# Matrix tiles that take tokens ahead of their norm in the second feed-forward and in block 2, with the angle tables made earlier

## The edit

The factor 1/rms of a token is the same for all features, so it can be put on a product's result instead of on its input. (1) The first three pairs of input tiles of the second feed-forward (gate and up, j 0 to 2; `RAW`) read `raw`: tokens times gain and (1 + scale), without the norm, with two more columns that hold the shift, so a tile's matmuls have 258 columns and column 256 of the result is the shift's part. `raw` is made in the loop of the mixer's last output tiles. VectorE multiplies the 256 columns by the factor behind the product; the shift's part goes in as the bias of Silu and as the scalar of the gating. The sum of squares comes behind the first tile, and norm, shift and split of the slices run while the other five tiles are multiplied. (2) The first five tiles of block 2 (`qi`, `ki`, `ck`; `UNSCALED`) read `raw2`, made slice by slice behind the feed-forward's output tiles, and VectorE takes them out of PSUM with the factor, instead of a copy by ScalarE. Their two sums of squares come behind the first tile. (3) The angle tables are made by VectorE and ScalarE during the feed-forward's output tiles; in block 2's order the two `ck` tiles go ahead of `wi`, and the steps `tab` with the fillers around them are gone, so the first `choose` comes behind one filler after `ki` instead of nine after `wi`, and the fillers left over go later. `angles` itself is moved and not changed.

```diff
@@ -111,6 +111,10 @@
 
 
 JOINT = 3
+RAW = 3
+BMID = {3: ("qi", 1), 6: ("ki", 0)}
+AMID = {1: ("up", 0), 4: ("gate", 1), 7: ("up", 1)}
+UNSCALED = ("qi", "ki", "ck")
 GROUPS = (range(0, 3), range(3, 6), range(6, 8))
 
 
@@ -153,8 +157,8 @@
 
 def second_order():
 
-    out = [("proj", "qi", 0), ("proj", "qi", 1), ("proj", "ki", 0), ("wi",)]
-    fillers = [("proj", "ck", j) for j in range(2)] + [("proj", "q2", j) for j in range(4)]
+    out = [("proj", "qi", 0), ("proj", "qi", 1), ("proj", "ki", 0), ("proj", "ck", 0), ("proj", "ck", 1), ("wi",)]
+    fillers = [("proj", "q2", j) for j in range(4)]
     fillers += [("proj", "vA", j) for j in range(4)] + [("proj", "u", j) for j in range(4)]
     fillers += [("proj", "g", j) for j in range(16)]
 
@@ -162,15 +166,7 @@
         if fillers:
             out.append(fillers.pop(0))
 
-    for p in range(4):
-        out.append(("tab", p))
-        fill()
-    fill()
-    fill()
-    out.extend([("rope2", "qi", 0), ("rope2", "qi", 1)])
-    fill()
-    fill()
-    out.append(("rope2", "ki", 0))
+    out.extend([("rope2", "qi", 0), ("rope2", "qi", 1), ("rope2", "ki", 0)])
     fill()
     for r in range(10):
         out.append(("choose", 0, r))
@@ -346,6 +342,11 @@
         hs = sb("hs", [128, 128])
         MX = [Hp(4 + k, 256, 512) for k in range(4)] + [Hp(k, 256, 512) for k in range(4)]
         cvw = C("conv")
+
+
+        raw = [AR[:, 5632 * n + 3568:5632 * n + 5632].rearrange("p (k c) -> p k c", k=8) for n in range(2)]
+        shc = small[:, 0:8]
+        raw2 = [Hp(k, 256, 512) for k in range(8)]
 
 
         uT = AA[:, 0:1024].rearrange("p (j t) -> p j t", j=4)
@@ -574,7 +575,13 @@
                     Ar = AR[:, :].rearrange("p (h k t) -> p h k t", h=2, k=len(js))
                     for j in js:
                         for w in ("gate", "up"):
-                            project((st_, w, j), [Hp(k, 0, N) for k in range(8)], N, lambda k: dv.at(st_, "h", k))
+                            if st_ == "f2" and j < RAW:
+                                project((st_, w, j), [(raw[0][:, k, :], raw[1][:, k, :]) for k in range(8)], 258,
+                                        lambda k: dv.at("mo", "raw", k))
+                            else:
+                                project((st_, w, j), [Hp(k, 0, N) for k in range(8)], N, lambda k: dv.at(st_, "h", k))
+                            if (st_, w, j) == ("f2", "gate", 0):
+                                total(("rms", "mo"), 256, "ones", sq(0, 1), po.at("sq", "mo", 6), sq(1, 2), dv.at("sqlast", "mo"))
                     for d, a, z in outs(st_, rn):
                         project((st_, "out", rn, d, a), [(Ar[:, 0, k, a:z], Ar[:, 1, k, a:z]) for k in range(len(js))], z - a,
                                 lambda k: dv.at(st_, "act", js[k]))
@@ -683,16 +690,18 @@
                     mm.also("out", w, c)
                     if w == "a":
                         banks.held.discard(banks.of["mo", c])
-            total(("rms", "mo"), 256, "ones", sq(0, 1), po.at("sq", "mo", 6), sq(1, 2), dv.at("sqlast", "mo"))
             ffn("f2", 256, F2)
-            total(("rms", "f2"), 256, "ones", sq(0, 1), po.at("sq", "f2", 6), sq(2, 3), dv.at("sqlast", "f2"))
-            total(("rms", "f2g"), 256, "ones", sq(1, 2), po.at("sq", "f2g", 6), sq(3, 4), dv.at("sqlast", "f2g"))
 
 
             for s in SEC:
                 if s[0] == "proj":
                     if s[1] == "vA":
                         natural(s[1:], 2, dv.at("sec", "h", 7))
+                    elif s[1] in UNSCALED:
+                        project(s[1:], raw2, 256, lambda k: dv.at("sec", "raw", k))
+                        if s[1:] == ("qi", 0):
+                            total(("rms", "f2"), 256, "ones", sq(0, 1), po.at("sq", "f2", 6), sq(2, 3), dv.at("sqlast", "f2"))
+                            total(("rms", "f2g"), 256, "ones", sq(1, 2), po.at("sq", "f2g", 6), sq(3, 4), dv.at("sqlast", "f2g"))
                     else:
                         project(s[1:], H256, 256, lambda k: dv.at("sec", "h", k))
                 elif s[0] == "wi":
@@ -701,7 +710,7 @@
                     _, w, j = s
                     X = qi[:, j, :] if w == "qi" else ki
                     o = bank("rope", w, j)
-                    q.wait_ge(*ac.at(w, j))
+                    q.wait_ge(*dv.at(w, j))
                     e.matmul(o[:, 0:256], K("perm3"), X, start=True, stop=True).then_inc(*mm.to("rope", w, j))
                 elif s[0] == "choose":
                     _, i, p = s
@@ -887,6 +896,11 @@
                 for rn, js in enumerate(rounds):
                     for j in js:
                         hi_for(st_, "up", j)
+                        if st_ == "f2" and j < RAW:
+                            q.wait_ge(*dv.at("shift", "gate", j))
+                            e.activation(sg[:, j % 2, 0:N], sg[:, j % 2, 0:N], ACT.Silu, bias=shc[:, 2 * j:2 * j + 1]).then_inc(
+                                *ac.to("silu", j))
+                            continue
                         q.wait_ge(*mm.at(st_, "gate", j))
                         if j >= 2:
                             q.wait_ge(*dv.at(st_, "act", j - 2))
@@ -1001,15 +1015,31 @@
                            bank_of("turn", "a", i)[:, :].rearrange("p (j q) -> p j q", j=4)).then_inc(*ac.to("mxa hi", i))
                 elif s[0] == "out":
                     hi_for(*s)
+                    if s[1:] == ("a", 0):
+                        q.wait_ge(*dv.at("f2", "co"))
+                        e.copy(raw[0][:, :, 256:258], M[:, 48:56, 0:1].broadcast_to([128, 8, 2])).then_inc(*ac.to("shift hi"))
                     if s[1] == "a":
+                        for d in (2 * s[2], 2 * s[2] + 1):
+                            q.wait_ge(*dv.at("mo", "x", d))
+                            e.activation(raw[0][:, d, 0:256], XT[:, d, 0:256], ACT.Copy, scale=co[:, d, 0:1]).then_inc(
+                                *ac.to("raw hi", d))
                         for d in (2 * s[2], 2 * s[2] + 1):
                             squares("mo", d, XT[:, d, 0:256], dv.at("mo", "x", d), sq(0, 1),
                                     (lambda k: sq(1 + (k - 1) % 3, 2 + (k - 1) % 3), 3, "mo"))
+            hi_for("f2", "gate", 0)
             root(("mo",), R(2, 3))
             for k in range(8):
+                if k in AMID:
+                    hi_for("f2", *AMID[k])
                 shifted("f2", k, k % 3, 1, M[:, 48 + k, :])
 
             def squares_f2(d, a):
+                q.wait_ge(*dv.at("f2", "x", d, 0))
+                e.activation(raw2[d][0], XT[:, d, 0:256], ACT.Copy, scale=co[:, d, 1:2]).then_inc(*ac.to("raw2 hi", d))
+                if d == 5:
+                    for o in (2, 0):
+                        q.wait_ge(*dv.at("angles", o))
+                        e.activation(rt[:, o:o + 2, :], rt[:, o:o + 2, :], ACT.Sin).then_inc(*ac.to("rt", o))
                 for key, first, scale, o in (("f2", 0, 1.0, 0), ("f2g", 1, C("g_fin")[:, d:d + 1], 1)):
                     if d == 7:
                         continue
@@ -1022,8 +1052,11 @@
             ffn("f2", 256, F2, squares_f2)
 
 
+            hi_for("qi", 0)
             root(("f2g",), R(0, 1))
             for k in range(8):
+                if k in BMID:
+                    hi_for(*BMID[k])
                 q.wait_ge(*dv.at("secf", k))
                 e.copy(H256[k][0], F[:, k % 3, 0:256]).then_inc(*ac.to("sec hi", k))
             root(("f2",), R(3, 4))
@@ -1032,8 +1065,10 @@
                     _, w, j = s
                     hi_for(w, j)
                     o = bank_of(w, j)[:, 0:256]
-                    if w in ("qi", "ki", "ck", "q2"):
-                        evac({"qi": qi, "ck": ck, "q2": q2}[w][:, j, :] if w != "ki" else ki, (w, j), o)
+                    if w in UNSCALED:
+                        continue
+                    if w == "q2":
+                        evac(q2[:, j, :], (w, j), o)
                         continue
                     q.wait_ge(*mm.at(w, j))
                     if w == "u":
@@ -1046,10 +1081,6 @@
                             *ac.to("ps", w, j))
                 elif s[0] == "wi":
                     hi_for("wi")
-                elif s[0] == "tab" and s[1] % 2:
-                    o = 2 - s[1] + 1
-                    q.wait_ge(*dv.at("angles", o))
-                    e.activation(rt[:, o:o + 2, :], rt[:, o:o + 2, :], ACT.Sin).then_inc(*ac.to("rt", o))
                 elif s[0] == "choose" and s[2] < 4:
                     _, i, p = s
                     q.wait_ge(*mm.at("ix", i, p))
@@ -1059,7 +1090,7 @@
                         *ac.to("ps", "ix", i, p))
                 elif s[0] == "keys":
                     if s[1] == 0:
-                        q.wait_ge(*ac.at("ck", 1))
+                        q.wait_ge(*dv.at("ck", 1))
                         e.activation(sq(0, 1), ck[:, 0, :], ACT.Square).then_inc(*ac.to("sq", "ck"))
                     elif s[1] == 1:
                         root(("ck",), R(1, 2))
```

(154 more changed lines are left out.)

8 lines of the change are left out of this document (removed).

## The program it belongs to

```python
def rmsnorm(x, g):
    y = x * lax.rsqrt(jnp.mean(x * x, axis=-1, keepdims=True) + EPS)
    return y * g

def first_block(x, c, ctx, c_ctx, ...):          # D_MODEL 1024, SEQ 256, CTX_LEN 256, D_FF 2816
    m = (silu(c) @ w_ada + b_ada).reshape(b, 1, 9, d)
    x = x + 0.5 * m[2] * swiglu(rmsnorm(x, norm_ffn1) * (1 + m[1]) + m[0], w_ffn1_in, w_ffn1_out)
    ...
    x = x + m[5] * (mix @ w_mix_out)
    x = x + 0.5 * m[8] * swiglu(rmsnorm(x, norm_ffn2) * (1 + m[7]) + m[6], w_ffn2_in, w_ffn2_out)
    return rmsnorm(x, final_norm)

def second_block(x, positions, ...):
    xn = rms_norm(h, norm1_g)
    u, v, q, c_kv, q_idx, k_idx, w_idx, gates = split(xn @ w_in)   # 512, 512, 512, 256, 256, 64, 4, 2048 columns
    y_a = chunked_spatial_gating(u, v, ...)
    k, vv = ...                                   # from rms_norm(c_kv)
    qi = partial_rope(q_idx, positions, 16); ki = partial_rope(k_idx, positions, 16)
    y_b = dsa_attention(qh, k, vv, qi, ki, w_idx * 0.5)            # top 64 keys of 256 for each token
    h = h + (g0 * (y_a @ w_a_out) + g1 * (y_b @ w_b_out)) @ w_o
    return h + peer(rms_norm(h, norm2_g), ...)    # 16 experts of 16384 for each of 8 heads, gathered rows
```

## The kernel as it stood

| | |
|---|---|
| median of 3 runs | 1705.64 us (1705.37 to 1706.95) |
| the profiled execution, its own time | 1701.7 us |
| its span | 1699.9 us |
| PE busy | 1476.3 us (87%) |
| DVE busy | 1122.1 us (66%) |
| ACT busy | 621.0 us (37%) |
| mean granted clock of TensorE | 0.946 |
| DVE `lo` of a weight tile, L1177 | 254 of them, 1141 ns mean |
| ACT `hi` of a weight tile, L847 | 254 of them, 964 ns mean |

### Profiler output for the unedited kernel

How to read it: one execution, slowest core, us unless ns; L and a number is a source line. 1 busy time by engine, 2 the same in 40 slices (tenths; PEclk the granted TensorE clock), 3 DMA queues, 4 the chain that set the end, 5 groups by cost and what they waited for, 6 DMA issues and landing times.

```text
span 1699.9 us, 19870 instructions
## 1 busy us (share of the span) xinstructions
PE 1476.3 (87%) x7335; PEld 1095.7 (64%) x7335; DVE 1122.1 (66%) x2223; ACT 621.0 (37%) x1352; POOL 378.6 (22%) x382
## 2 busy tenths in 40 slices
PE   6899999999999799989986899777787878977777
PEld 6788888889888799989975798333333333423232
DVE  6866765558755666556578568786868678444444
ACT  2322222225546444444443364333333334222222
POOL 2000110003000000010000213543434445643430
PEclk9899999999999899998988999998888989999999
DMA  9554685446432455553321456999999999999998
GB/s 378 187 166 142 201 282 166 141 154 209 158 100 75 126 187 181 171 174 121 103 93 38 142 174 270 422 421 421 421 421 406 379 394 387 422 422 422 422 420 335
DMA packets 87632, 435.85 MB, mean 256 GB/s; under 512 B 9776, under 2 KB 14000, under 8 KB 54512
## 3 DMA queue, kind: packets, MB, share of 16 engines
q0 software_dynamic: 45024, 298.08, 43.8%
q1 hardware_dynamic: 42512, 136.50, 24.5%
HBM read 433.50 MB, written 1.05 MB: 256 GB/s over the span
## 4 chain that ended last, share of the span: by engine, by line
PE 58%; DVE 21%; DMA 12%; ACT 6%; issue 2%; POOL 0%; SPq 0%; ACTq 0%; DVEq 0%; POOLq 0%
PE ps L515 15%; PE ps L517 14%; PE ps L516 14%; DMA WF<-in_puv,AB 11%; PE ps L827 11%; DVE WR L1177 2%; DVE WF L1926 1%; ACT L1152 1%; ACT WR L847 1%; DVE ring L1926 1%; DVE work L1235 1%; DVE HF L1926 1%; DMA ring<-in_w_adaT 1%; DVE AF L1863 1%; PE ps L635 1%
## 5 line engine op out<-in xcount | busy, mean ns | idle before, releaser
L515 PE MATMUL ps<-HR,WR 128*128 128x256 f32 (+1 forms) x1288 | 414.7, 322 | 19.4 <-DVE WR L1177 10.1
L1177 DVE TENSOR_TENSOR WR<-ring,WR 128x1024 fp32r<-128x1024 f32 (+2 forms) x254 | 288.4, 1141 | 187.1 <-ACT WR L847 186.7
L516 PE MATMUL ps<-HR,WR 128*128 128x256 f32 (+1 forms) x1288 | 407.5, 316 | 0.0
L517 PE MATMUL ps<-HR,WR 128*128 128x256 f32 (+1 forms) x1288 | 407.2, 316 | 0.0
L847 ACT CAST WR<-ring 128x1024 fp32r<-128x1024 f32 (+2 forms) x254 | 243.4, 964 | 344.1 <-PE ps L517 343.8
L515 PEld LDWEIGHTS ps<-HR,WR 128*128 128x128 f32 x1288 | 251.2, 195 | 39.3 <-issue 21.9
L516 PEld LDWEIGHTS ps<-HR,WR 128*128 128x128 f32 x1288 | 251.8, 195 | 14.8 <-issue 0.8
L517 PEld LDWEIGHTS ps<-HR,WR 128*128 128x128 f32 x1288 | 251.2, 195 | 13.8
L827 PE MATMUL ps<-ring,AB 128*128 128x512 f32 x256 | 126.0, 636 | 40.9 <-ACT AB L1162 40.9
L827 PE MATMUL ps<-HF,AB 128*128 128x512 f32 x252 | 127.7, 642 | 35.9 <-ACT AB L1162 35.9
L827 PE MATMUL ps<-WF,AB 128*128 128x512 f32 x256 | 124.7, 631 | 33.7 <-ACT AB L1162 33.7
(11 more groups left out here) (292 smaller groups left out, 2313.8 us busy)
## 6 DMA issues: line engine op xcount, KB each, us to landing
AB<-in_w_adaT POOLq DMA_DIRECT2D x56, 512.0 KB, 4.4
ring<-in_f1i SPq DMA_DIRECT2D x44, 512.0 KB, 4.2
ring<-in_f2i SPq DMA_DIRECT2D x44, 512.0 KB, 3.4
ring<-in_w SPq DMA_DIRECT2D x33, 512.0 KB, 3.5
ring<-in_f1o SPq DMA_DIRECT2D x21, 512.0 KB, 4.0
ring<-in_f2o SPq DMA_DIRECT2D x16, 512.0 KB, 3.6
ring<-in_wq SPq DMA_DIRECT2D x16, 512.0 KB, 4.3
ring<-in_mi SPq DMA_DIRECT2D x12, 512.0 KB, 4.3
```

Source lines behind the costliest of these rows:

```text
L515: e.matmul(o, l[0], r[0], start=first, stop=False)
L516: e.matmul(o, l[0], r[1], start=False, stop=False)
L517: return e.matmul(o, l[1], r[0], start=False, stop=last)
L1177: e.tensor_tensor(WS[:, m % NSP, 1, 0:nk * cols], ring[:, (NA + m) % NS, 0:nk * cols], WS[:, m % NSP, 0, 0:nk * cols].bitcast(F32), ALU.su ...
```

## A guess before measuring

TensorE was taken to bound the second feed-forward, idling at both borders during the norm, and VectorE the later choice of keys. Terms of 9, 9 and 6 us sum to 24 us: 1682 us, range 1672 to 1695.

## Timing with the edit

The edit saved 1.0% of the run time.

| | before | changed |
|---|---|---|
| median of 6 runs | 1705.38 us | 1689.56 us |
| ratio, 95% interval | | 0.9896 (0.9866 to 0.9925) |
| profiled execution: its time, span | 1701.7, 1699.9 us | 1679.32, 1677.6 us |
| PE, DVE busy | 1476.3, 1122.1 us | 1473.7, 1134.2 us |
| mean granted clock | 0.946 | 0.96 |

The ratio compares the mean times and says 17.7 us less (12.8 to 22.9 us). One of the six runs of the changed kernel took 3093.93 us in a slow state, for a reason that nothing here shows; it counts in the median above and not in the ratio. The spans of the two profiled executions are 22.3 us apart; the one of the changed kernel is the fastest of its runs (the others took 1684.58 to 1690.56 us), so its trace shows more gain than the typical run had.

What follows compares the result with a forecast made beforehand.

Steps and rivals of the forecast that it cites:

- the first border: Mixer to second feed-forward: raw tokens let the first tile start almost at once; 13.5 us removed, 4.5 given back, 9 us.
- the second border: Feed-forward to block 2: gap 755.6 to 765.9 us plus about 3 us slow clock, less what remains; 9 us.
- block 2's new order of steps: Block 2: first choice of keys six fillers earlier, about 17 us of TensorE work moved to where it has room; 6 us.
- the 4.5 us that the forecast charged: First border: given back through waits for the last two slices, the sum of squares and later VectorE; 4.5 us.
- 3 us of slow clock: Second border: slow clock counted beside the gap of 755.6 to 765.9 us; about 3 us.
- The way to the other side: Both borders: VectorE falls behind, TensorE stalls, its clock falls, moved tiles stretch the choice of keys; 1712 us; slower 0.03.

## Review

### Why the total came out as predicted and its parts did not

The kernel was forecast at 1682 us, 24 us faster, within 1672 to 1695 us. It measured 1689.56 us, a ratio of 0.9896 (0.9866 to 0.9925), so 17.7 us faster by the ratio. That is inside the range, but all three terms of the sum were missed, in opposite directions, and the total came near by luck. The three parts are: raw tiles (tiles that read tokens ahead of their norm) at the first border, from the mixer to the second feed-forward; the same at the second border, from there to block 2; and block 2's new order of steps with the angle tables made early. All stage times below come from one trace for each kernel. The first stage alone, with the same instructions, came out 210.2 and 211.6 us in two of them, so differences of about 1.4 us mean nothing.

**The main cause is the order of block 2's steps, with the angle tables made early.** The forecast gave 6 us to it. With six projection tiles (the fillers) put back ahead of the first choice of keys, and all else kept, the ratio was 0.9991 (0.9970 to 1.0011): nearly all of the gain is gone. With both borders undone and only order and tables kept, it was 0.9925 (0.9899 to 0.9951), and the stretch from the mixer's first residual to the first gathered row took 458.4 us against 474.8 before, 16.4 us less. The reasoning was right in kind: tiles were moved from a place where TensorE was full to one where it waits for VectorE. The price was sized wrong. The forecast had six tiles, about 17 us of TensorE work, move; it charged VectorE 1.2 us for the low part of each tile and counted 6 us of gain. Measured, the changed kernel against the one with the fillers put back, TensorE's idle time from the second border to the gated products fell from 27.9 to 16.3 us and the same 1092 matmuls took 3.6 us less. The waits name the place. One of 11.2 us, a transpose of the softmax that VectorE releases, is there in both kernels whose fillers end before the second choice of keys does (in the kernel before, last filler out of PSUM at 920.9 us, choice ended at 930.8 us), and gone in the changed kernel, where they outlast it (913.0 and 903.9 us). Charging each moved low part to VectorE as new time was wrong, as VectorE has idle time of its own there: with the same work (131.7 and 131.1 us busy) its idle time in that stretch fell from 54.5 to 39.9 us. The clock was left out of that term. In the profile before it stood at 0.77 and 0.50 in the windows 920 to 930 and 930 to 940 us, and that wait of 11.2 us lies inside them. The two levels are in the Trainium skill as well ("TensorE: Matmul & The Clock Gate", Part 1): 1.2 GHz after idle time, 2.4 GHz after sustained work. The trace agrees on the levels, with a step from matmul to matmul of 0.21 us at 0.50 and 0.12 us at 1.00; but not every fall here had idle time ahead of it (see the last section).

**Early tables are part of it.** With the tables made in block 2 again, in one piece ahead of the choice of keys, and the fillers left where the change puts them, the stretch from the second border to the gated products was 7.1 us longer in the trace, with one new wait of 5.84 us ahead of the first product of the choice of keys. So about half of what the order gives is there only because the tables are ready. The timing of that kernel (0.9917, 0.9893 to 0.9941) is too wide to confirm the size.

**The first border gave almost nothing, where 9 us were forecast.** The step that failed is the 4.5 us that the forecast charged for what is given back. It saw the danger (VectorE must do norm, eight slices and weight parts within six tiles) and priced it too low: it had 13.5 us removed and 4.5 given back, and nearly all of it came back. Part of the 13.5 was never idle time either: the gap was taken as 553.5 to 564.2 us, 10.7 us, but TensorE waited for 8.5 of them, and the matmuls of the sums, which fill the rest, are still done. Undoing this border alone cost 1.4 us in the trace (211.6 against 210.2 us for the stage) and 1.9 us by the middle values of the timing. Neither is clear of noise: three more kernels with this border as changed took 211.5 to 211.6 us for the stage, and with the second border undone as well, undoing this one changed nothing (458.4 against 458.6 us). Waits of 4.1 and 4.4 us ahead of the first tile became 2.1 us inside it and 5.6 us behind the fifth (4.5 in one piece), and then the clock was at 0.50 (1.2 GHz) from 580 to 585 us: the idle time and the half clock were moved by 20 us and not removed. What ate the gain, in good part, is the order of VectorE's queue and not only its load. Between slices it came to each weight tile's low part just when ScalarE began the high part, and stood for 1.52, 1.12 and 1.12 us. ScalarE in turn then waited 1.69 us each time for the next slice. Making these low parts one slice later, with the same work, cut the waits for weights from 5.6 to 1.6 us and the stage from 210.2 to 205.5 us. Its ratio is 0.9872 (0.9847 to 0.9897), an interval that overlaps the changed kernel's. So by the trace some 5 to 6 of the forecast's 9 us could be had from the raw tiles after all (205.5 us for the stage against 211.6 without them). The Trainium skill ("TensorE: Matmul & The Clock Gate", Architectural detail) has ScalarE and VectorE take their instructions strictly in order. By that rule a low part that isn't ready holds all behind it. The trace agrees: the slices' scaling stood behind it, with its operands ready.

**The second border gave about half of the 9 us forecast, or less.** With it alone undone, the way from the mixer's first residual to the first gathered row was 4.9 us longer in the trace, 3.6 of it behind the border (the ratio, 0.9908 with 0.9879 to 0.9937, is too wide to size it). The step that failed is the size of the gap. The forecast took 755.6 to 765.9 us, 10.3 us, as removed. But it read this from the profile's chain of waits, which leaves TensorE for another engine while 16 output matmuls are still to start: the last stands at 757.42 us, and the gap is 8.4 us. The matmuls of the sums fill 2.5 of these, so TensorE was idle for 5.9 us, and with the change it still idles 2.0 us in that stage:

```profile
757.50:765.90 8.40, 2.48 (x11) 1.25 (x9) 7.12 (x14) 1.71 (x4) 1.80 (x3) 0.94 0.40 139
```

The forecast also took 3 us of slow clock as removed. In the changed kernel the clock falls later, at 774.3 us in the small tile `wi`, whose 48 matmuls then take 8.4 us instead of 5.3 with the border undone; busy time up to the end of `wi` is 24.6 us with the border changed and 24.9 without.

**Together.** Undone one at a time the three parts cost 1.4, 4.9 and 16.0 us in the traces, 22.3 in all, against 21.1 us for the whole. The 4.9 and the 16.0 each hold some 1.3 us of spread in the first stage; without it the sum is a little below the whole. An interaction of more than a few us would show, and none does. The timed gain is smaller, 17.7 us, with an interval that reaches from 12.8 to 22.9 us. The sum of 24 us was near by luck: a border overrated by 8 us and one by 4 to 5 stood against an order underrated by 10.

**The way to the other side** that was named, VectorE falling behind at both borders with the clock falling again, did happen at the first border. It cost what the raw tiles had given there, and no more. At the second border VectorE kept up with the weights; the only wait there is 1.96 us, ahead of `wi`, though the clock did fall again in `wi`.

### What to carry to other kernels

Where filler work is dealt out one piece a step beside a chain bound by another engine, count first when the fillers run out against when the chain ends: here their place was worth about 15 us, and the removal of two norm gaps at most 6 us. When a gap ahead of a stage is filled by work that needs the norm later, the norm's own work meets the weight parts in one in-order queue, so let the second engine take up what the first prepares one step later than it is prepared: here that took 4.7 us off the stage. Count a half clock as moved until a trace shows that no new wait has taken its place.

### What the runs showed of the hardware beyond what was expected

The clock can fall without idle time ahead of it. With the second border undone, TensorE was busy without a gap from 763.8 us on. `wi` (48 matmuls with 4 moving columns) ran from 780.9 to 786.1 us at full clock, and right behind it the clock fell: it was at 0.66 in the next window:

```profile
780.00:785.00 5.00, 5.00 (x47) 5.00 (x46) 1.97 (x2) 1.32 (x2) 0.00 (x0) 1.00 0.58 182
785.00:790.00 5.00, 5.00 (x26) 4.46 (x26) 2.74 (x9) 1.05 (x1) 0.00 (x0) 0.66 0.26 97
```

In every trace here the clock was low during or right behind `wi`. What brings it about is not shown, as no run took `wi` away.

The same instructions take a different time from run to run. The mixer's first residual came at 543.9 us in the changed kernel's trace and at 553.1 us in that with the weights one slice later, though all instructions ahead of it are the same. From 500 to 543 us the clock stood at 1.00 in the one and at 0.72 in the other. That is as large as most parts of this change, and is why parts were compared between the same instructions and not by spans.
